# Reciprocal roots moved from ScalarE to GpSimd, and the router's logits moved into the output stage, in a two-layer trunk with a mixture of experts

### What is the reference?

```python
h = rmsnorm(x, norm1_g) * (1 + sc1) + sh1
out, new = even_mixer(...) if l % 2 == 0 else odd_mixer(...)      # mLSTM + window attention | MLA + neighbourhood
x = x + g1 * out
h = rmsnorm(x, norm2_g) * (1 + sc2) + sh2
x = x + g2 * hier_moe(h)

def rmsnorm(x, g):
    return x * lax.rsqrt(jnp.mean(x * x, axis=-1, keepdims=True) + EPS) * g
```

### What was edited?

Five things change.

1. The roots of `stage_output`, `stage_mlstm` and `stage_odd` go to POOL, as an addition of eps and a power. The division by n goes into the scale of ACT's square. ACT has no logarithm there any more, and so no change of its tables.
2. `stage_output` on PE: tile t - 1 is turned behind `multiply(t, 1)`, no longer between the two products; on DVE its copy moves behind the second update.
3. `gate` comes in two transfers, one per row. ACT waits for the second before it issues the two stores of the mLSTM's states in layer 0.
4. The router's weights are loaded in `stage_output`, and the logits made there: per tile (36 x 128) in between the turns, into bank 1, copied by ACT, turned by token into bank 4. DVE in `stage_router` starts with the bias.
5. `stage_router` has a buffer of its own for each of the six row parts, and ACT's first exponential stands behind the third part.

```diff
 def stage_output
+                sp.dma_start(gate[:, g, :], spread(T.mod_dram[l, g, 2 * D:3 * D])).then_inc(gate_in[g].sem, gate_in[g].adds(16))
+            (four loads of the router's weights and biases, then load_ahead as before)
...
+                act.wait_ge(gate_in[1].sem, gate_in[1].at(16))
                 (the two stores of states)
...
-                act.activation(stat[:, 1, t:t + 1], stat[:, 0, t:t + 1], ACT.Ln, scale=1.0 / D, bias=T.c("eps"))...
-                act.activation(stat[:, 2, t:t + 1], stat[:, 1, t:t + 1], ACT.Exp, scale=-0.5)...
-                modulated.copy_out(act, turns_x, hT, modulated.scalar, 0, 2 * t, 2 * t + 2)
+                if t:
+                    modulated.copy_out(act, turns_x, hT, modulated.scalar, 0, 2 * t - 2, 2 * t)
+            modulated.copy_out(act, turns_x, hT, modulated.scalar, 0, 2 * NT - 2)
+            act.wait_ge(logits.sem, logits.at(NT))
+            act.copy(by_expert[:, :], T.ps[0:N_GRP + N_EXP, LOGIT_BANK, 0:TOK])...
+        def _(pool):
+            for t in range(NT):
+                pool.wait_ge(squares.sem, squares.at(t + 1))
+                nc.gpsimd.tensor_scalar(stat[:, 0, t:t + 1], stat[:, 0, t:t + 1], EPS, None, ALU.add)...
+                nc.gpsimd.tensor_tensor(stat[:, 1, t:t + 1], stat[:, 0, t:t + 1], T.c("half")[:, 0:1], ALU.pow)...
...
                 update(t, 0)
+                update(t, 1)
                 if t:
                     modulated.copy_out(dve, turns_x, hT, modulated.vector, 1, 2 * t - 2, 2 * t)
-                update(t, 1)
...
 def stage_odd, gpsimd
+            root(QA)
+            root(KV)
             pool.wait_ge(loads.sem, loads.at(LOADS))
             (four copies of pe rows)
+            for n in (Q, NQ, K):
+                root(n)
             (the straight half of the rotation of q, then of k)
+            root(NK)
...
 def stage_router
-        rows = sb("rows", [P, 3, HALF])
+        rows = sb("rows", [P, 2 * NT, HALF])
...
             for n, (t, a) in enumerate(row_parts):
+                if n == NT:
+                    act.wait_ge(shifted.sem, shifted.at(1))
+                    act.activation(g_exp[:, :, :], g_exp[:, :, :], ACT.Exp)...
                 act.wait_ge(turned.sem, turned.at(n + 1))
-                if n >= 3:
-                    act.wait_ge(done.sem, done.at(16))
```

More of the change, by code:

```diff
@@ L1957, in stage_odd, with stage_router @@
     T.end_stage()
-def stage_router(T, l, hT, plan):
-    nc, I = T.nc, T.I
+def stage_router(T, l, hT, plan, router):
+    nc = T.nc
     R = N_GRP + N_EXP
```

157 lines of the change are left out of this document (80 added, 77 removed).

### Where does the old version spend its time?

One profiled execution on the slowest core, in us unless ns is written; L12 is line 12 of the kernel. 1 busy time (PEld: TensorE's weight loads), 2 busy tenths in 40 slices (PEclk: granted clock), 3 DMA queues, 4 the chain that ended last, 5 costly groups with the idle time before them and its releaser, 6 DMA issues. The chain is left out here.

```text
span 1754.7 us, 19421 instructions
## 1 busy us (share of the span) xinstructions
PE 1373.0 (78%) x8064; PEld 749.4 (43%) x8064; DVE 513.4 (29%) x975; ACT 328.7 (19%) x748; POOL 183.5 (10%) x195
## 2 busy tenths in 40 slices
PE   5899988655977789877814998996598787988772
PEld 3544444324544445444402446652354444544440
DVE  0152224423222222222203285531332221322222
ACT  1123333430100001000002253422110000100000
POOL 0020010000211111101002001000011111111102
PEclk8899999776999999999966997998699999999996
DMA  9627659544999999999991313005399999999994
GB/s 341 250 79 247 231 167 357 210 179 157 423 423 424 425 425 423 424 423 423 408 363 47 108 66 81 1 25 201 145 424 424 424 424 424 421 424 423 425 403 161
DMA packets 113290, 519.86 MB, mean 296 GB/s; under 512 B 37261, under 2 KB 43085, under 8 KB 88625
## 3 DMA queue, kind: packets, MB, share of 16 engines
q1 hardware_dynamic: 83888, 493.32, 69.5%
q10 hardware_dynamic: 18560, 11.80, 2.3%
q0 software_dynamic: 10752, 13.48, 2.3%
HBM read 516.34 MB, written 23.15 MB: 307 GB/s over the span
## 5 line engine op out<-in xcount | busy, mean ns | idle before, releaser
L2284 PE MATMUL ps<-ring,e_xT 128*64 128x256 f32 x3968 | 476.9, 393 | 99.2 <-DMA ring<-in_moe_w_gate 55.0
L2284 PEld LDWEIGHTS ps<-ring,e_xT 128*64 128x64 f32 x3968 | 291.5, 135 | 304.7 <-issue 104.6
L2298 PE MATMUL ps<-ring,e_hidT 128*64 128x512 f32 x992 | 230.9, 607 | 49.3 <-DMA ring<-in_moe_w_down 48.9
L2298 PEld LDWEIGHTS ps<-ring,e_hidT 128*64 128x64 f32 x992 | 76.5, 139 | 163.4 <-issue 113.4
L2342 POOL DMA_INDIRECT expert_rows<-e_y,table x64 | 65.3, 1020 | 766.1 <-DVE e_y L2457 766.1
L2457 DVE COPY e_y<-ps 128x512 f32<-128x512 f32 x64 | 44.3, 692 | 309.2 <-PE ps L2298 309.2
L2424 ACT ACTIVATE e_sig<-ps 128x256 f32<-128x256 f32 x64 | 24.6, 385 | 536.6 <-PE ps L2284 536.6
L1079 PE MATMUL ps<-ring,hT 128*128 128x512 f32 (+1 forms) x288 | 120.9, 575 | 5.0 <-ACT hT L336 5.0
L2465 DVE RECIPROCAL e_sig<-e_sig 128x256 f32<-128x256 f32 x64 | 112.2, 1753 | 2.2
L2463 DVE TENSOR_SCALAR e_sig<-e_sig 128x256 f32<-128x256 f32 x64 | 18.9, 295 | 300.4 <-ACT e_sig L2424 300.4
L1928 PE MATMUL ps<-ring,hT 128*128 128x512 f32 (+1 forms) x192 | 81.0, 584 | 1.5 <-ACT hT L336 1.5
(11 more groups left out here) (323 smaller groups left out, 1277.1 us busy)
## 6 DMA issues: line engine op xcount, KB each, us to landing
ring<-in_moe_w_gate SPq DMA_DIRECT2D x62, 2048.0 KB, 26.8
ring<-in_moe_w_up SPq DMA_DIRECT2D x62, 2048.0 KB, 26.9
ring<-in_moe_w_down SPq DMA_DIRECT2D x62, 2048.0 KB, 27.0
ring<-in_ada_w SPq DMA_DIRECT2D x24, 2048.0 KB, 12.2
ring<-in_even_w_in SPq DMA_DIRECT2D x5, 2048.0 KB, 18.6
ring<-in_odd_w_in SPq DMA_DIRECT2D x3, 2048.0 KB, 26.8
held<-expert_rows SPq DMA_DIRECT2D x12, 512.0 KB, 9.5
ring<-in_even_w_out SPq DMA_DIRECT2D x2, 2048.0 KB, 12.2
```

The source lines that it names most:

```text
L2284: ins = nc.tensor.matmul(T.ps[f * BLK:(f + 1) * BLK, bank, 0:FF // 2].rearrange("p (q b) -> p q b", b=2), mine, weights[:, c, f], start=(c ...
L2298: ins = nc.tensor.matmul(T.ps[n * BLK:(n + 1) * BLK, bank, :], mine, weights[:, j, n * HALF:(n + 1) * HALF], start=(j == 0), stop=(j == FC ...
```

### How long did it take before?

| | |
|---|---|
| median of 2 runs | 1756.19 us (1756.04 to 1756.35) |
| the profiled execution | 1756.46 us, its span 1754.7 us |
| granted TensorE clock, mean of the span | 0.922 |
| PE busy | 1373.0 us (78%) |
| DVE busy | 513.4 us (29%) |
| ACT busy | 328.7 us (19%) |
| POOL busy | 183.5 us (10%) |
| read from HBM | 516.34 MB |

### What did the forecast say?

Experts were taken as bound by their weights, output and router stages by a chain of short results. Terms -17 - 16.1 + 11.5 - 18.5 = -40.1 on 1756.46 gave 1716 us, range 1705 to 1731.

### Faster or slower?

New time over old: 0.9744, so faster.

The kernel after takes 1711.21 us (median of 2 runs, 1709.85 to 1712.57) against 1756.19 us: a ratio of 0.9744, with a 95% interval of 0.9702 to 0.9786. The profiled execution took 1709.85 us, and its span is 1707.9 us, 46.8 us less than the span of 1754.7 us before.

The account below looks back on a forecast made before the run.

Parts of the forecast that it names:

- The root, small case: Small roots on POOL instead of ACT: read-out to h about 1.1 us instead of 3.15, gain 2.0 us wherever on the path.
- mLSTM and output of layer 0: Layer 0 up to the router: shorter root waits and reordered turns start the router's stage at about 360 instead of 376.97, -17.
- Router of layer 0: Layer 0's router stage: with logits ready and no buffer wait, ranks come at 10.9 us instead of 27.0, -16.1.
- the six parts' stores and the held units end before the stage's 22 us do: Layer 0's router stage: row stores and held units (7.9 MB, 19 us) finish in time and do not hold its end.
- rival C: Tails, router stages: longer chain from half clock (+4, +2), gate at 332 (+3), row stores (+2 each); 1727 (1721 to 1735), 0.20.
- Odd stage: Layer 1's odd stage: POOL's wide roots cost +8.3 at L718, +2.7 at nk's root, plus smaller terms; +11.5.
- taken as the multiplication has it: Odd stage: POOL's power holds up DVE's two-input operations as a POOL multiplication does, so L718 stands 8.3 us later.
- rival B: Odd stage: the power does not hold DVE's port, so 6 us less there; 1710 (1705 to 1715), chance 0.22.
- Output and router of layer 1: Layer 1: router's stage starts at 1211.8 instead of 1212.18, ranks 10.9 us in instead of 29.0; together -18.5.
- A: Whole kernel: the sum of the prediction's terms holds, 1709 to 1724; chance 0.50.
- D: Experts' stage bound by its stream from the held units' landing on, so the gain is given back; 1750, chance 0.05.
- E: Odd stage: POOL's power costs far more by value or column, 0.72 us a column above 0.157; slower, 1792, chance 0.03.

Follow-up runs that it names:

- the split: Kernel after, held expert's three loads retimed: first at once, second when the row stores landed, third after the first gathered block; 1704.82 us, ratio 0.9709.

### Why was the prediction right, and where it was off?

1716 us was forecast and 1711.21 measured, inside the range of 1705 to 1731 and on the side of faster by over 2%. The sum was -40.1; it is -46.8 by the profiled spans. Some of the nearness is luck: two blocks came out 9.4 us better than forecast (layer 0 up to the router, and the odd stage) and two 3.2 us worse, by errors that have nothing to do with each other. By its steps:

**The root, small case: right in size.** 1.0 us from read-out to h, 1.1 forecast. No table load is left in the output stages.

**mLSTM and output of layer 0: -21.9 instead of -17.** The walk's first stations were early: PE's first product started at 320.31 (forecast 321.6), the gate was there at 326.44 (329), and the sum was read out at 332.51 (334.7). From there on the walk held: the last turn came at 349.14 (351.3), 2.2 us early like the read-out, with DVE the later chain, as forecast. The gate's term was a choice by the DMA share of the earlier trace rows, made 2.6 us too late. The other 2.7 us lie in the tail. (Of the whole 4.9 us, up to 3.2 are this execution's: in the other kernels with the same code the router's stage starts at 355.9 to 358.3, so -18.7 to -21.0, and the first update, forecast for 329, at 327.1 to 329.8.) The step that failed is "so the last turn stands at 351.3 after an idle PE, at half clock". The idling was 2.42 us and the turn took 1.16 us, at full clock, and the logits 3.69 us instead of 5 to 6. That the price of the half clock is real where the idling is longer was shown by the kernels with the old order (3.30 us, then 1.97) and with the roots on ACT (4.55, then 1.94).

**Router of layer 0: -14.4 instead of -16.1.** The ranks came 9.2 us into the stage instead of 10.9 (the prediction's own terms, 6.5 and 4.1, add up to 10.6), so that term was -17.8: `both` was ready at 5.7 us, PE's six row parts were done at 5.1 us, and from `both` to the ranks it took 3.5 us. But "the six parts' stores and the held units end before the stage's 22 us do" failed. The prediction called this cover thin and named what would happen; it priced it only in rival C, at 2 us each. It is 3.4 us in layer 0 and 4.0 in layer 1: from the ranks to the first gather the stage takes 16.0 and 16.7 us, where before it took 12.6. The run with later held loads showed the wait, and with the split the next stage begins 0.3 us behind the table.

**Odd stage: +7.0 instead of +11.5.** nk's root was right (2.75, with 2.7 forecast). The step "taken as the multiplication has it" failed: a power does not hold DVE. But neither was rival B's +3.0 at L718 right, since B had no price for the opposite: k's addition waits for DVE, 1.8 us, and 4.9 came out. I had read the earlier trace rows as a rule on POOL and not on the multiplication. Rival B's own argument, that little of a power is reading and writing, was the better one.

**Output and router of layer 1: -17.0 instead of -18.5.** The router's stage starts 52.9 us into this block (forecast 53.3) and the ranks come 8.7 us later (10.9), which would have made -21.1; the row stores took 4.1 back.

**Rivals.** A came out, with B's mechanism in a part. Of C only the row stores did; D and E did not: the experts kept their length in both layers, and a power of 32 columns cost 5.45 to 7.66 us, far from the 0.72 us a column more that E needed. (C's four terms, 2, 4, 3 and twice 2, add up to 13 and so to 1729, not 1727.)

**What was right without my having shown it.** The prediction treated root and order as one walk, so it did not need their shares. The runs show that the shares are not additive (10, 10 and 15.7), and that my own expectation of the middle tiles being hidden was wrong, because DVE and not PE is the longer chain.

One more row bears on the clock. In before the second turn of layer 0 followed 3.90 us of idling, as long as the 3.89 of the first, and yet took 1.15 us:

```profile
359.73 1.15 PE L381 MATMUL ps<-const,out_h 128*128 128x128 f32 x8 [3.90 <-DVE out_h L663]
```

Before the first gap PE had worked 13.11 us on end, the last 5.4 of them at a granted clock of 1.00; before the second 8.76 us, the last 2.8 at 1.00. The clock was at 0.50 in the first turn and at 0.95 on average in the second. So neither the idling just ahead nor the length of the work ahead of it tells the clock here, and I would not forecast it again from one row. What decides stays open.

### What carries over to other kernels?

A chain of short results is walked on every engine that it crosses, and the longer chain per tile decides what a saved us is worth; two edits that shorten the same wait are not to be added. A function that is cheap on one column can be dear on thirty: here POOL's power pays at one and at three columns and loses to two table loads at 24 and more, where four such roots stand on DVE's path. A root on ACT with fewer than two table loads was not tried. When a stage gets shorter, ask of each transfer that it used to cover whether it still ends in time, and move bulk loads into stretches in which the DMA engines have nothing else, not merely behind the urgent ones.

### What did the runs show of the hardware?

- A POOL power that is under way does not slow a DVE operation with two SBUF inputs (2.55 and 2.56 us beside it, 2.55 without it). A POOL multiplication does (3.25). A POOL addition or power that is issued while such a DVE operation runs takes 1.8 to 2.3 us longer, 0.30 becoming 2.08 or 2.54, 4.18 becoming 6.50 and 5.45 becoming 7.66.
- SP's issue of the router's narrow weights took 6.08 us in layer 0 of after, 5.5 to 6.4 in eight other kernels with this order, 10.89 in one more and about 1.0 us in layer 1, and that of the first bias 3.2 to 3.9 us; in before they took 0.66 and 0.65 in layer 0. The long ones all ended between 324.2 and 327.5, when the ring's loads ran out; that these held them is not shown. Nothing that is needed at once stood behind them, but an urgent load issued by SP after them would be late.
- PE's turn of eight pieces took 1.16 us behind 2.42 us of idling and 1.97 us behind 3.30 (granted clock 0.50), but 1.15 us behind 3.90 in another place.
- The transfer of the gate rows (1 MB) took 10.2 us to land in after and 15.0 us where it was issued 4.1 us earlier, while the ring's loads were still under way (DMA share 0.8 to 1.0).
